# Weights of a two-layer hybrid block laid out in memory as whole 2 MB units

### Which function is being tuned?

```python
for l in range(DEPTH):                                   # DEPTH = 2, x is (1, 256, 1024)
    h = rmsnorm(x, norm1_g[l])
    ... = jnp.split(h @ w_in[l], split_idx, axis=-1)     # forgetting + dilated attention, SSD
    x = x + mix @ w_out[l]
    h = rmsnorm(x, norm2_g[l])
    x = x + memory_cross_attention(h, m, xa_wq[l], xa_wkv[l], ..., xa_wo[l])
    h = rmsnorm(x, norm3_g[l])
    x = x + hierarchical_moe(h, ..., exp_w1[l], exp_w3[l], exp_w2[l])

# an expert e: w1, w3 are (1024, 512), w2 is (512, 1024); a token goes to 2 of 32 experts
(jax.nn.silu(xb @ w1[e]) * (xb @ w3[e])) @ w2[e]
```

### Which lines change?

All weights are laid out on the host, before the launch, in the order in which they are loaded: each unit is 2 MB (smaller for narrow projections) with one contiguous run per partition, 16 KB for a full unit. An expert unit now holds two rows per partition of all four experts, so TensorE works on one unit at a time and gives it back singly. The last two units of w2 are split by column half instead, each with two rows, in every quad; they are one transfer each, and the semaphores `row_in` and `down_half` are gone. For the first quad of a layer, the last unit still comes in two parts.

```diff
-            def expert_rows(l, q, n):
-                name, rows, pair = ("exp_w1", "exp_w3", "exp_w2")[n // 4], n % 4 // 2, n % 2
-                w = a[name][l][four(2, q * QUAD + 2 * pair)]
-                return w.rearrange("e (p c) n -> p e (c n)", p=P)[:, :, rows * 2048:(rows + 1) * 2048]
+            def expert_unit(l, q, n):
+                return a["experts"][l, q * MOE_UNITS + n]
...
-                v = a[name][l].rearrange("(c p) n -> p c n", c=KC)
-                return w, v[:, :, c0 + i * 512:c0 + i * 512 + w]
+                n = KC * unit_width(unit)
+                at_ = DENSE_AT[unit]
+                return n, a["dense"][l, at_:at_ + P * n].rearrange("(p n) -> p n", p=P)
...
-                if q < 2 and n < 2:
-                    w = a["exp_w1"][l][four(QUAD, q * QUAD)].rearrange("e (p c) n -> p e (c n)", p=P)
-                    sp.dma_start(ring[:, i % SLOTS, :].rearrange("p (e n) -> p e n", e=QUAD),
-                                 w[:, :, n * 1024:(n + 1) * 1024]).then_inc(landed[i % SLOTS], 16)
-                    return
-                if q == NQ - 1 and n >= MOE_UNITS - 2:
-                    c = n - (MOE_UNITS - 2)
-                    w = a["exp_w2"][l][four(QUAD, q * QUAD)].rearrange("e (p c) n -> p e c n", p=P)
-                    place = ring[:, i % SLOTS, :].rearrange("p (c e n) -> p c e n", c=2, n=512)
-                    for k, done in enumerate((row_in[c], landed[i % SLOTS])):
-                        sp.dma_start(place[:, k], w[:, :, 2 + k, c * 512:(c + 1) * 512]).then_inc(done, 16)
-                    return
-                sp.dma_start(by_expert(ring[:, i % SLOTS, :]), expert_rows(l, q, n)).then_inc(landed[i % SLOTS], 16)
+                sp.dma_start(ring[:, i % SLOTS, :], expert_unit(l, q, n)).then_inc(landed[i % SLOTS], 16)
...
-                    elif i % 2 == 0:
-                        u = landed_rows(i // 4, i % 4 // 2, 512)
+                    u = landed_unit(i).rearrange("p (e c n) -> p e c n", e=QUAD, c=2)
...
-                    if by_rows:
-                        last.then_inc(s.units_used, 1)
-                    elif i % 2 == 1:
-                        last.then_inc(s.units_used, 2)
+                    last.then_inc(s.units_used, 1)
...
-                u = landed_rows(2, 0, 1024)
                 for i in range(2):
+                    u = landed_unit(MOE_UNITS - 4 + i).rearrange("p (e n) -> p e n", e=QUAD)
                     for c in range(2):
-                        last = down(u, range(QUAD), i, c)
-                last.then_inc(s.units_used, 2)
+                        last = down(u[:, :, c * 512:(c + 1) * 512], i, c)
+                    last.then_inc(s.units_used, 1)
...
+                for c in range(2):
+                    rows = last_rows(c)
+                    for r in range(W2_ROWS):
+                        last = down(rows[r], 2 + r, c)
+                    last.then_inc(s.units_used, 1)
```

More of the change, by code:

```diff
@@ L2 @@
 from contextlib import ExitStack
+import numpy as np
 import concourse.bass as bass
@@ L77 @@
 X_AFTER = 3
+W2_ROWS = 2
 EXTRA_AT = [RING_AT[("moe", _l, X_AFTER, MOE_UNITS - 1)] + 1 for _l in range(DEPTH)]
@@ L210, with unit_width @@
 G_X, G_MEM, G_2 = 0, 1, 2
+def unit_width(unit):
+    return IN_COLS.get(unit[0], (0, 512))[1]
+DENSE_UNITS = [("kv", _i) for _i in range(4)] + [_u for _u in DENSE[0] if _u[0] != "kv"]
+DENSE_AT = {}
+_o = 0
+for _u in DENSE_UNITS:
+    DENSE_AT[_u] = _o
+    _o += P * KC * unit_width(_u)
+DENSE_W = _o
 SCATTER = [(t, c) for c in range(2) for t in range(NT)]
-MoeSems = namedtuple("MoeSems", "units_used down_half sel_ready selg_ready gath_full XG_ready selt_full SELT_ready up_tanh "
+MoeSems = namedtuple("MoeSems", "units_used sel_ready selg_ready gath_full XG_ready selt_full SELT_ready up_tanh "
                      "hid_ready hidt_full HIDT_ready YS_ready scat_full v_moe x_added")
@@ L443, in trunk @@
         e_shift, e_exp = sem("e_shift", 1), sem("e_exp", 1)
-        row_in = [sem(f"row_in{c}", 16) for c in range(2)]
         chosen_ready, sel_begun = sem("chosen_ready", 2 + NT), sem("sel_begun", 1)
@@ L543, in _, with dense @@
         def _(sp):
[L544 to L549, removed]
-                v = a[name][l].rearrange("(c p) n -> p c n", c=KC)
-                return w, v[:, :, c0 + i * 512:c0 + i * 512 + w]
+            def dense(l, unit):
+                n = KC * unit_width(unit)
+                at_ = DENSE_AT[unit]
+                return n, a["dense"][l, at_:at_ + P * n].rearrange("(p n) -> p n", p=P)
             def slot_free(i):
@@ L566, in dense_load, with last_unit_row @@
                 slot_free(i)
-                w, src = dense(l, *unit)
-                sp.dma_start(ring_view(i % SLOTS, w), src).then_inc(landed[i % SLOTS], 16)
-            def expert_rows(l, q, n):
-                name, rows, pair = ("exp_w1", "exp_w3", "exp_w2")[n // 4], n % 4 // 2, n % 2
-                w = a[name][l][four(2, q * QUAD + 2 * pair)]
-                return w.rearrange("e (p c) n -> p e (c n)", p=P)[:, :, rows * 2048:(rows + 1) * 2048]
[L576 to L582, removed]
+                n, src = dense(l, unit)
+                sp.dma_start(ring[:, i % SLOTS, 0:n], src).then_inc(landed[i % SLOTS], 16)
+            def expert_unit(l, q, n):
+                return a["experts"][l, q * MOE_UNITS + n]
+            def last_unit_row(l, r):
+                cols = slice(r * (UNIT // W2_ROWS), (r + 1) * (UNIT // W2_ROWS))
+                return expert_unit(l, 0, MOE_UNITS - 1)[:, cols]
             def ring_load(l, q, n):
@@ L588, in ring_load @@
                     alone(sp)
-                    sp.dma_start(by_expert(spare[i]), expert_rows(l, q, n)).then_inc(spare_in[i], 16)
+                    sp.dma_start(spare[i], expert_unit(l, q, n)).then_inc(spare_in[i], 16)
                     return
@@ L629, in head_loads @@
                         alone(sp)
-                        sp.dma_start(dqt_sco[:, :], last_unit(l, 0)).then_inc(half_in, 16)
+                        sp.dma_start(dqt_sco[:, :], last_unit_row(l, 0)).then_inc(half_in, 16)
                         continue
@@ L634, in head_loads @@
                         slot_free(i)
-                        sp.dma_start(by_expert(ring[:, i % SLOTS, :])[:, 1, :], last_unit(l, 1)
+                        sp.dma_start(ring[:, i % SLOTS, UNIT // W2_ROWS:], last_unit_row(l, 1)
                                      ).then_inc(landed[i % SLOTS], 16)
@@ L642, in head_loads @@
                     spare_free(l, i)
-                    sp.dma_start(by_expert(spare[i]), expert_rows(l, 0, n)).then_inc(spare_in[i], 16)
+                    sp.dma_start(spare[i], expert_unit(l, 0, n)).then_inc(spare_in[i], 16)
             def kv_load(i):
@@ L651, in kv_load @@
                 alone(sp)
-                w, src = dense(1, "kv", i)
-                sp.dma_start(view(ahead, 0, KC, w), src).then_inc(kv_in, 16)
+                n, src = dense(1, ("kv", i))
+                sp.dma_start(ahead[:, 0:n], src).then_inc(kv_in, 16)
             def extra_loads(l, q, n, s):
@@ L662, in extra_loads @@
                         alone(sp)
-                    sp.dma_start(by_expert(ring[:, slot, :]), expert_rows(l, q, k)).then_inc(extra_landed[slot], 16)
+                    src = a["experts"][l][four(1, q * MOE_UNITS + k)].rearrange("u p n -> p u n")
+                    sp.dma_start(ring[:, slot:slot + 1, :], src).then_inc(extra_landed[slot], 16)
             for l in range(DEPTH):
@@ L803, in quad @@
                 for c in range(2):
[L804 to L809, removed]
+                    act.wait_ge(*used(s, n, MOE_UNITS - 1 + c))
                     nc.scalar.copy(YS[:, c * 512:(c + 1) * 512], bank[B_DOWN[c]][:, :]).then_inc(s.YS_ready, 1)
@@ L1570, in quad, with landed_unit @@
             def quad(l, q, n, s, between=None):
-                def landed_unit(i, width):
+                def landed_unit(i):
                     if s is extra:
@@ L1577, in landed_unit, with last_rows @@
                         pe.wait_ge(extra_landed[slot], (n * MOE_TURNS + i // SLOTS + 1) * 16)
-                        u = ring[:, slot, :]
-                    elif (l, q, i) in AGAIN:
+                        return ring[:, slot, :]
+                    if (l, q, i) in AGAIN:
                         k = SPARE_UNITS.index(i)
                         pe.wait_ge(spare_in[k], at(spare_in[k], l, 32))
-                        u = spare[k]
-                    elif q == 0 and i in SPARE_UNITS:
+                        return spare[k]
+                    if q == 0 and i in SPARE_UNITS:
                         k = SPARE_UNITS.index(i)
                         pe.wait_ge(spare_in[k], at(spare_in[k], l, 16))
[L1586 to L1597, removed]
+                        return spare[k]
+                    k = RING_AT["moe", l, q, i]
+                    pe.wait_ge(landed[k % SLOTS], (k // SLOTS + 1) * 16)
+                    return ring[:, k % SLOTS, :]
```

(77 more changed lines are left out.)

### Where does the old version spend its time?

One profiled execution on the slowest core, in us unless ns is written; L12 is line 12 of the kernel. 1 busy time (PEld: TensorE's weight loads), 2 busy tenths in 40 slices (PEclk: granted clock), 3 DMA queues, 4 the chain that ended last, 5 costly groups with the idle time before them and its releaser, 6 DMA issues.

```text
span 1413.4 us, 14473 instructions
## 1 busy us (share of the span) xinstructions
PE 1144.7 (81%) x5946; PEld 560.0 (40%) x5946; DVE 330.9 (23%) x867; ACT 199.2 (14%) x460; POOL 46.0 (3%) x87
## 2 busy tenths in 40 slices
PE   8999999997868687766869999999966757666666
PEld 5775455552323232222315776466322213222121
DVE  1216544142011110101102286233211101011011
ACT  3024413110101000000002252231000000000000
POOL 1111001000000000000000200100000000000000
PEclk9999999999989898888979999999988888778888
DMA  9663274389999999999999354546999999999998
GB/s 372 230 238 119 95 281 161 149 312 424 427 425 426 425 426 427 425 426 428 427 421 357 129 179 171 226 169 217 417 428 428 427 427 426 427 428 427 428 427 326
DMA packets 95990, 478.00 MB, mean 338 GB/s; under 512 B 4438, under 2 KB 11054, under 8 KB 49326
## 3 DMA queue, kind: packets, MB, share of 16 engines
q1 hardware_dynamic: 94999, 475.25, 82.7%
q10 hardware_dynamic: 919, 1.74, 0.3%
HBM read 475.92 MB, written 1.05 MB: 337 GB/s over the span
## 4 chain that ended last, share of the span: by engine, by line
PE 52%; DMA 40%; DVE 4%; issue 1%; SPq 1%; ACT 1%; POOL 0%; DVEq 0%; ACTq 0%; POOLq 0%
PE bank L1540 49%; DMA ring<-exp_w 39%; PE bank L1547 3%; SPq L605 1%; SPq L607 1%; DVE fox_ssd L1274 0%; DVE proj_ht L1102 0%; DMA con<-const 0%; DVE X L1112 0%; DVE Y L1428 0%; DVE Y L1365 0%; DVE Y L1360 0%; DVE keys_values L1031 0%; DVE proj_ht L1026 0%; DVE dqt_sco L1364 0%
## 5 line engine op out<-in xcount | busy, mean ns | idle before, releaser
L1540 PE MATMUL bank<-ring,proj_ht 128*32 128x512 f32 (+3 forms) x3376 | 585.3, 686 | 211.9 <-DMA ring<-exp_w 203.8
L1540 PEld LDWEIGHTS bank<-ring,proj_ht 128*32 128x32 f32 (+1 forms) x3376 | 206.1, 138 | 531.7 <-issue 500.5
L1112 DVE TENSOR_TENSOR X<-X,bank 128x512 f32<-128x512 f32 x64 | 44.1, 688 | 293.7 <-PE bank L1540 293.7
L1540 PE MATMUL bank<-ring,H 128*128 128x512 f32 x256 | 112.5, 593 | 0.0
L1540 PE MATMUL bank<-proj_ht,H 128*128 128x128 f32 x512 | 73.3, 295 | 23.1 <-DVE proj_ht L1057 16.7
L1540 PEld LDWEIGHTS bank<-proj_ht,H 128*128 128x128 f32 x512 | 64.4, 201 | 60.1 <-issue 33.1
L1102 DVE SCALAR_TENSOR_TENSOR proj_ht<-Y,bank 128x512 f32<-128x512 f32 x16 | 17.1, 1066 | 279.8 <-PE bank L1540 279.8
L1540 PE MATMUL bank<-fox_ssd,proj_ht 128*128 128x512 f32 (+1 forms) x160 | 68.4, 626 | 3.5 <-ACT fox_ssd L810 2.2
L1540 PEld LDWEIGHTS bank<-ring,H 128*128 128x128 f32 x256 | 48.0, 190 | 55.8 <-issue 55.0
L1540 PE MATMUL bank<-ahead,conv_mem 128*128 128x512 f32 x128 | 56.6, 595 | 1.8 <-DVE keys_values L1031 1.8
L1540 PE MATMUL bank<-ring,conv_mem 128*128 128x512 f32 x128 | 56.5, 594 | 0.0
(11 more groups left out here) (214 smaller groups left out, 797.6 us busy)
## 6 DMA issues: line engine op xcount, KB each, us to landing
ring<-exp_w SPq DMA_DIRECT2D x174, 2048.0 KB, 20.4
ring<-w_in SPq DMA_DIRECT2D x8, 2048.0 KB, 19.1
ring<-exp_w SPq DMA_DIRECT2D x10, 1024.0 KB, 16.2
ring<-xa_wkv SPq DMA_DIRECT2D x4, 2048.0 KB, 8.0
ring<-w_out SPq DMA_DIRECT2D x4, 2048.0 KB, 7.6
ring<-xa_wq SPq DMA_DIRECT2D x4, 2048.0 KB, 7.5
ring<-xa_wo SPq DMA_DIRECT2D x4, 2048.0 KB, 7.8
ahead<-xa_wkv SPq DMA_DIRECT2D x4, 2048.0 KB, 23.4
```

The source lines that it names most:

```text
L1112: v.tensor_tensor(x, x, bank[scatter_bank(s, q, i)][:, :], ALU.add).then_inc(s.x_added, 1)
L1540: return nc.tensor.matmul(dst, lhsT, rhs, start=start, stop=stop)
```

### How long did it take before?

| what | value |
|---|---|
| time, median of 3 | 1412.42 us (1411.8 to 1414.82) |
| profiled execution, span | 1413.4 us |
| TensorE matmul busy | 1144.7 us, 81% |
| VectorE, ScalarE, GpSimd busy | 330.9, 199.2, 46.0 us |
| DMA, all queues | 478.00 MB in 95990 packets, mean 338 GB/s |
| mean granted clock of TensorE | 0.914 |
| chain that ended last | PE 52%, DMA 40%, DVE 4% |
| expert stages by the slices of the page | about 300 to 750 us and 990 to 1400 us |

### Faster or slower?

The kernel now needs 0.56% less time.

| | before | after |
|---|---|---|
| time, median of 4 each | 1412.95 us | 1405.76 us (1405.12 to 1405.9) |
| ratio, with its 95% interval | | 0.9944 [0.993, 0.9958] |
| profiled execution, span | 1413.4 us | 1404.1 us |
| TensorE matmul busy | 1144.7 us | 1146.6 us |
| DMA | 478.00 MB in 95990 packets | 477.99 MB in 36021 packets |

The kernel is 7.2 us faster, 0.56%. The two profiled spans differ by 9.3 us; the medians are what counts, and the traces say where to look.

The account below looks back on a forecast made before the run. The prediction took the DMA engines' rate in the expert stages, some 840 us, as the bound. Its terms, -6.6 - 1 - 1 + 2.5, summed to about -6 us: 1406.5 us, with a range of 1397 to 1414.

Parts of the forecast that it names:

- the expert stages go by the rate of the DMA engines: Expert stages: DMA engines fully busy, share 1.01, at 426 to 427 GB/s; some 840 us go by this rate.
- 16 KB runs raise it by 0.8%, 6.6 us: Full queue of the expert stages: 16 KB runs at 426 GB/s per full share, 0.8% more, 6.6 us of 840 us.
- 5 ns on a run: One DMA engine: 81.3 ns per 2 KB run, 310 ns per 8 KB run, hence 5 ns fixed and 0.0372 ns a byte.
- giving units back singly brings nothing: Expert units: giving back singly moves work earlier, but a queue that never starves gains nothing by it.
- faster dense loads bring nothing inside the dense stages: Dense stages: TensorE is busy for 104.65 of 105 us and 37.87 of 40, so faster loads bring nothing.
- The microsecond that the prediction gave to the first projections of the second layer: Start of the second layer: its first projections gain perhaps another 1 us.
- the last unit of a layer lands whole: End of each layer: four products more stand behind the last landing; counted as +2.5 us in the sum.
- 1.6 us at the very end: Kernel's end: four more products cost 1.6 us, from twenty records in 3.88 us, two records a product.
- a slower kernel, by sixteen engines reading neighbouring runs of one unit: Expert loads: contiguous 2 MB units draw on memory less evenly, 1.5% off the rate, 12.6 us, 1425 us; slower chance 0.10.
- -1 - 1 + 2.5: Beside -6.6: layers' last two units, formerly 2 KB runs, -1 us; second layer's first projections, -1; whole last units, +2.5.
- the 2 us forecast: The two 1 us gains: last two units of each layer (0.5 us each layer), and second layer's first projections.

### Why was the prediction right, and which of its terms were off?

The forecast was 1406.5 us; measured were 1405.76 us, against 1412.95 before.

**The main cause is the length of a run.** Each run costs a DMA engine some 4.4 ns besides its bytes, and the expert stages, some 840 us, go by the rate of sixteen full engines. (A run is the bytes that lie next to each other in memory for one partition.) With the kernel after changed in one thing only, expert runs of 8 KB instead of 16 KB, it took 1412.21 us: 6.45 us of the gain gone, and the rate at 427 instead of 430 GB/s. With 4 KB runs it took 1426.43 us at 421 GB/s. Counted in runs: 403 MB of expert weights are 1536 runs of 16 KB on each engine. Halving their length adds 1536 runs, 6.8 us by 4.4 ns each, with 6.45 measured; quartering it adds 4608, 20.3 us, with 20.7 measured. The landings show it too: in the two layers together the last expert unit but one came 6.3 us later with 8 KB runs and 19.0 us later with 4 KB runs.

- The prediction said that the expert stages go by the rate of the DMA engines and that 16 KB runs raise it by 0.8%, 6.6 us. This held. It had put 5 ns on a run from two stretches of the trace before, at 415 GB/s with mostly 2 KB runs and at 427 with 8 KB; three lengths gave 4.4 ns. The closeness has luck in it, as two simplifications pulled opposite ways. The stretch taken as all 2 KB runs had only half its bytes in them, which makes the fixed time too small: 2130 packets of 2 KB are 4.4 of its 8.31 MB, by the line below. And both rates were divided by a DMA share above 1, 1.03 and 1.01, which makes it larger; without this division the same rates give 3.0 ns and 4.0 us instead of 5 ns and 6.6 us. Counting packets and bytes of the stretch and of 350 to 700 us (21636 packets, 149.18 MB) gives 5.4 ns, an estimate from a stretch of only 20 us. The DMA line of that stretch, kernel before, 725 to 745 us:

```profile
DMA packets 2709, 8.31 MB, mean 415 GB/s; under 512 B 103, under 2 KB 103, under 8 KB 2233
```

- It said that giving units back singly brings nothing as long as the queue never starves. With pairs put back the queue moved 430 GB/s as before, and TensorE waited 205.0 us for experts instead of 190.1. The kernel took 1407.4 us: 14.9 us more of waits came with 1.6 us more of time, since most of them only share out differently what the engine has to wait for the same landings. Whether they cost anything isn't resolved, as the intervals overlap while all five executions lie above the other's four.
- It said that faster dense loads bring nothing inside the dense stages. That holds, but four dense units, of the second layer's cross-attention, are not loaded there: they come in the middle of the first expert stage, where the queue is full, and the prediction overlooked them. In 2 KB runs they are 4096 runs instead of 512, 224 more on each engine, an estimate of 1.0 us by 4.4 ns each. With the dense units back in 2 KB runs, 0.19% fewer bytes arrived between 350 and 700 us, and the kernel took 1407.13 us, 1.4 us more, with intervals that overlap. The microsecond that the prediction gave to the first projections of the second layer is not shown apart from this.
- It put 2.5 us against the change because the last unit of a layer lands whole. With the last units of each layer in two transfers the kernel took 1402.97 us, so the cost was about 2.8 us. The sum was well sized, but its parts were not. It said 1.6 us at the very end and as much or less between the layers; the traces, whose spans differ by 3.9 us, show 1.1 us at the end and 2.9 us between the layers. The 1.6 us came from a row of the chain of waits that mixes two things, twenty records in 3.88 us. Four of the twenty are the scatter, and the sixteen records of the products take 1.92 us, so four products are 1.0 us. Between the layers, the products that were held back ran in part at 1.2 GHz, and the scatter behind them took 3.78 us instead of 1.98; how much of the 2.9 us is the clock stays open. The timeline of the kernel before, where those twenty records stand apart:

```profile
1403.58 1.98 PE L1540 MATMUL bank<-fox_ssd,proj_ht 128*128 128x512 f32 x4 [0.69 <-ACT fox_ssd L810]
1405.49 1.92 PE L1540 MATMUL bank<-ring,proj_ht 128*32 128x512 f32 x16
```

- It gave 10% to a slower kernel, by sixteen engines reading neighbouring runs of one unit. With runs 192 KB apart the kernel took 1406.8 us at the same 430 GB/s, not to be told from 1405.76: neighbouring runs and runs 192 KB apart arrive alike. The slower side did not come true.
- All but the run length was forecast to cost half a microsecond net (-1 - 1 + 2.5). By the kernel with 8 KB runs it brought 1.0 us, which the interval [0.9984, 1.0002] doesn't tell from nothing. That the whole last units cost 2.8 us of it means that other parts gained more than the 2 us forecast. Two of them were overlooked. One is the four dense units in the full queue, 1.0 us by the estimate above. The other is the first units of w1, 2 MB each and eight in all, which had come in 4 KB runs; as 8 KB runs they are 128 fewer on each engine, an estimate of 0.6 us. And 0.6 to 1.2 us of the differences between single traces lie ahead of the first expert stage and also show between kernels that do the same there. The split of this rest stays open.

What the Trainium skill's page "DMA: Bandwidth & Descriptors" states fits these numbers. Its section "Where 436 GB/s comes from" gives 435.2 GB/s as the ceiling of the sixteen ports; the runs here, carried on to endless length by 0.0369 ns a byte, give 433.5. Its section "Why small descriptors are slow (HBM only)" tells of about three fixed cycles for each packet, at the page's 850 MHz an estimate of 3.5 ns; measured were 4.4. That section works its example at 256 bytes; whether its cause is the one at work here, no run shows. In this kernel the fixed time decides 0.5% of the whole between 8 KB and 16 KB runs.

### What carries over to other kernels?

Where a stretch has a DMA share of 1.0, its length is the bytes over the rate, and the rate can be read per run: take two such stretches with different run lengths, count their packets and bytes, and solve for a fixed time per packet and a time per byte (sixteen engines times the length of the stretch is the sum of both). That gives the worth of a longer run ahead of any build; here 5.4 ns from the trace before, where three lengths of the expert runs, counted in the same way, gave 4.6 to 4.7. The pieces of the two stretches have to be counted and not guessed by their commonest length. In such a stretch, waits of the compute engine are worth little by themselves: 14.9 us more of them, with units given back in pairs, came with 1.6 us more of time. At the ends of the stretch it is the other way round: there the last transfers want to be small, each with its own semaphore, which here was worth about 2.8 us more, with 8 KB runs in only four of the units. And loads for a later stage can pass through the full stretch, as the four cross-attention units did: look there before calling a load free.

### What did the runs show of the hardware?

- The fixed time of a run is not hidden when the queue is full: 609.2, 306.8 and 155.6 ns for 16, 8 and 4 KB lie on a line with 4.4 ns at zero bytes. A contiguous 16 KB run is one packet: 10343 packets for 150.61 MB.
- Spreading the runs of a transfer 192 KB apart changed neither the rate (430 GB/s) nor the packets (10349 against 10343).
- At the change of layers the granted clock stood at 0.50 from 736 to 742 us, behind an idle time of 2.93 us, and the scatter on the chain took 3.78 us instead of 1.98. An idle time like this alone doesn't tell it: with 8 KB runs TensorE was idle for 2.84 us at the same place, and the clock behind it was 1.00.
